# Dilated attention heads over keys and queries sorted by residue class, and halo scores in two parts, in one inference step on eight cores

### Which function is being tuned?

```python
DILATED_BRANCHES = ((128, 1), (512, 4), (2048, 16))
def dilated_branch_prompt(q, k, v, window, dil, slopes):
    # Query t reads positions t - j*dil for j = 0..window//dil.
    ...
    dist = qi + Q_BLOCK - ki
    valid = (dist >= 0) & (dist <= n_units) & (blk * Q_BLOCK - Q_BLOCK + ki >= 0)
    bias = -slopes[:, None, None] * (dist * dil).astype(jnp.float32)
    s = jnp.where(valid[:, None], s + bias, NEG_INF)
...
def fox_prompt(q, k, v, logf):          # over all keys up to the query
    s = s + ci.transpose(0, 2, 3, 1)[..., None] - c_key[:, :, :, None, :]   # c = cumsum(log f)
    s = jnp.where(key_pos[None, :] <= q_pos[:, None], s, NEG_INF)
```

### What does the change do?

The host sorts the prompt's keys: positions 0 to 511 of a core's rolled sequence by residue modulo 4 (four tiles of 128 keys, one per class), 512 to 767 likewise (two tiles with two classes each), and the last 256 stay in order. The core's own queries of the dilated heads are sorted by class when they are evacuated, so 32 queries share a class. A dilated head then scores, for each class, the 128 early keys of the class, the 128-key tile that holds its middle keys, and for all queries the last 256: 512 columns in place of 1024. Bias tables of two such heads fit into one load, so twelve tables are loaded in place of sixteen. Since keys are no longer in order, the forget sums are sorted back before the cumulative sum and by class after it. Besides, `sum_forgets` moves behind the second query job, the scores of a pair after the first dilated one wait for fewer bias units, the halo's scores of the first five key blocks move ahead of the last key job, and the steps around them are reordered.

```diff
+PAIRS_A = HEADS // 2
+FAR = SEQ - 2 * P
+B_KEYS = 4 * P
+B_COLS = [(0, 32), (32, 64), (64, 97), (97, HALO + OWN)]
 KEY_BLOCKS = 2 + 4
 UNITS = 2 * HEADS
 TABLES = 10
+TABLE_LOADS = HEADS + HEADS // 2
...
-    table_of = lambda u: table_at(u % TABLES)
+    load_of = lambda u: u if u < HEADS else HEADS + (u - HEADS) // 2
+    table_of = lambda u: table_at(load_of(u) % TABLES) if u < HEADS else \
+        table_at(load_of(u) % TABLES)[:, u % 2 * B_KEYS:(u % 2 + 1) * B_KEYS]
...
-    by_act = lambda u, e: not (u % 2 and e)
-    turns = [(0, 0), (0, 1), (1, 0), (1, 1), (2, 0), (2, 1), "halo"] + [(u, e) for u in range(3, UNITS) for e in range(2)]
+    by_act = lambda u, e: not (u % 2 and e) if u < HEADS else u % 2 == 0
+    turns = [(u, e) for u in range(4) for e in range(2)] + ["halo"]
+    turns += [(u, e) for u in range(4, HEADS) for e in range(2)] + [(u, 0) for u in range(HEADS, UNITS)]
     turn_at = {t: i for i, t in enumerate(turns)}
-    turn_bank = lambda t: 4 if t == "halo" else 4 + t[1]
+    turn_bank = lambda t: 4 if t == "halo" else 4 + (t[1] if t[0] < HEADS else t[0] % 2)
+    last_turn = lambda u: (u, 1) if u < HEADS else (u, 0)
...
-            ins = copy(probs_t[:, m % 2, 4 * e:4 * e + 4, s, HALO:], bank.rearrange("p (b q) -> p b q", b=4))
+            turned = bank.rearrange("p (b q) -> p b q", b=4)
+            if u < HEADS:
+                ins = copy(probs_t[:, m % 2, 4 * e:4 * e + 4, s, HALO:], turned)
+            else:
+                copy(probs_t[:, m % 2, 0:4, s, 0:96], turned[:, :, 0:96])
+                ins = copy(probs_t[:, m % 2, 0:4, s, 96 + HALO:], turned[:, :, 96:P])
...
-            for u in range(TABLES, UNITS):
+            for u in range(TABLES, TABLE_LOADS):
                 load_bias(u)
-            sp.wait_ge(sem("biased"), TABLES)
+            sp.wait_ge(sem("biased"), UNITS - 4)
...
+                if m < PAIRS_A:
+                    nc.gpsimd.tensor_copy(probs_t[:, m % 2, :, :, 0:HALO], halo_cols(m)).then_inc(sem("halo_put"), 1)
+                    return
+                nc.gpsimd.tensor_copy(probs_t[:, m % 2, 1:4, :, 96:96 + HALO], halo_cols(m)[:, 5:8])\
+                    .then_inc(sem("halo_put"), 1)
+                for q in range(HALO):
+                    nc.gpsimd.tensor_copy(probs_t[:, m % 2, 0, :, 96 + q:97 + q], halo_cols(m)[:, 2 + q, :, q:q + 1])\
+                        .then_inc(sem("halo_put"), 1)
...
+            def score_dilated(m, i):
+
+                banks = [2 * (m % 2) + s for s in range(2)]
+                queries = [qp[half(s), m, HALO:HALO + OWN] for s in range(2)]
+                keys = [kp[half(s), i, 0:SEQ] for s in range(2)]
+                for r in range(4):
+                    own = slice(32 * r, 32 * r + 32)
+                    for s in range(2):
+                        for piece, tile in enumerate((r, 4 + r // 2)):
+                            nc.tensor.matmul(pp[own, banks[s], piece * P:(piece + 1) * P], queries[s][:, own],
+                                             keys[s][:, tile * P:(tile + 1) * P], start=True, stop=True)
+                for s in range(2):
+                    nc.tensor.matmul(pp[:, banks[s], 2 * P:4 * P], queries[s], keys[s][:, FAR:SEQ], start=True, stop=True)\
+                        .then_inc(sem("scored"), 1)
+
             def score(m):
 
                 if m == 0:
                     for n in range(JOBS - 2):
                         if bank_of(n) < 4 and earlier_in_bank(JOBS - 1 - (7 - bank_of(n))) <= n:
                             wait_evacuated(pe, n)
+                elif m <= PAIRS_A:
+                    pe.wait_ge(sem("biased"), 2 * m)
                 else:
-                    pe.wait_ge(sem("biased"), 2 * m)
+                    pe.wait_ge(sem("biased"), 2 * m - 2)
                 i = key_block(m)
+                if m >= PAIRS_A:
+                    score_dilated(m, i)
+                    return
                 for j in range(4):
                     for s in range(2):
...
-            def score_halo():
-
-                wait_evacuated(pe, JOBS - 1)
+            def score_halo(blocks):
+
+                wait_evacuated(pe, JOBS - 1 if KEY_BLOCKS - 1 in blocks else JOBS - 2)
                 pe.wait_ge(sem("halo_built"), 4)
-                for i in range(KEY_BLOCKS):
+                for i in blocks:
                     for c in range(4):
                         last = nc.tensor.matmul(pp[c * 32:(c + 1) * 32, 6, 0:SEQ // 4], q_halo[:, 32 * i:32 * i + 32],
                                                 kp[:, i, c * SEQ // 4:(c + 1) * SEQ // 4], start=(i == 0), stop=(i == KEY_BLOCKS - 1))
-                last.then_inc(sem("halo_scored"), 1)
+                if KEY_BLOCKS - 1 in blocks:
+                    last.then_inc(sem("halo_scored"), 1)
...
-                for e in range(2):
+                for e in range(2 if u < HEADS else 1):
...
-                    for e in range(2):
+                    for e in range(2 if m < PAIRS_A else 1):
...
+                if m < PAIRS_A:
+                    for b in range(8):
+                        for s in range(2):
+                            kv = KV_OF[2 * m + s]
+                            last = nc.tensor.matmul(pp[half(s), 6 + m % 2, 0:HALO + OWN], v_a[:, b, kv * HEAD:(kv + 1) * HEAD],
+                                                    probs_t[:, m % 2, b, s, :], start=(b == 0), stop=(b == 7))
+                else:
+
+                    parts = [(2, 6, (0, HALO + OWN)), (3, 7, (0, HALO + OWN)), (1, 4, (0, 64)), (1, 5, (64, HALO + OWN))]
+                    parts += [(0, r, B_COLS[r]) for r in range(4)]
+                    for n, (b, tile, (c0, c1)) in enumerate(parts):
+                        for s in range(2):
+                            h = 2 * (m - PAIRS_A) + s
+                            last = nc.tensor.matmul(pp[half(s), 6 + m % 2, c0:c1], v_b[:, tile, h * HEAD:(h + 1) * HEAD],
+                                                    probs_t[:, m % 2, b, s, c0:c1], start=(n == 0), stop=(n == len(parts) - 1))
...
+            score_halo(range(KEY_BLOCKS - 1))
             job(JOBS - 1)
             turn(0)
-            score_halo()
+            score_halo(range(KEY_BLOCKS - 1, KEY_BLOCKS))
+            turn(1)
             score(2)
-            turn(1)
             turn(2)
+            turn(3)
             turn_halo()
             score(3)
-            turn(3)
...
-                nc.scalar.copy(mix[:, m, 0:HALO + OWN], pp[:, 6 + m % 2, 0:HALO + OWN]).then_inc(sem("out_read"), 1)
+                out = pp[:, 6 + m % 2, 0:HALO + OWN]
+                if m < PAIRS_A:
+                    nc.scalar.copy(mix[:, m, 0:HALO + OWN], out).then_inc(sem("out_read"), 1)
+                    return
+                by_class = mix[:, m, HALO:HALO + OWN].rearrange("p (j r) -> p r j", r=4)
+                nc.scalar.copy(by_class[:, 0:3, :], out[:, 0:96].rearrange("p (r j) -> p r j", r=3))
+                nc.scalar.copy(mix[:, m, 0:HALO], out[:, 96:96 + HALO])
+                nc.scalar.copy(by_class[:, 3, :], out[:, 96 + HALO:]).then_inc(sem("out_read"), 1)
...
+                else:
+                    nc.vector.tensor_copy(lf_row[:, FAR:SEQ], bank[:, FAR - BANK:BANK])
+                    nc.vector.tensor_copy(in_order(lf_row, BANK, 64), by_class(bank, 0, 64)).then_inc(sem("dve_evac"), 1)
+
...
-                nc.vector.tensor_scalar(forget, sums, -1.0, sum_all[:HEADS, :], ALU.mult, ALU.add).then_inc(sem("forget_scanned"), 1)
+                for first, count in ((0, P), (BANK, 64)):
+                    nc.vector.tensor_scalar(by_class(forget, first, count), in_order(sums, first, count), -1.0, sum_all[:HEADS, :],
+                                            ALU.mult, ALU.add)
+                nc.vector.tensor_scalar(forget[:, FAR:SEQ], sums[:, FAR:SEQ], -1.0, sum_all[:HEADS, :],
+                                        ALU.mult, ALU.add).then_inc(sem("forget_scanned"), 1)
...
+
+                if m < PAIRS_A:
+                    scaled_part(0, T).then_inc(sem("dve_evac"), 1)
+                else:
+                    scaled_part(0, HALO)
+                    scaled_part(HALO + OWN, T)
+                    scaled_part(HALO, HALO + OWN, lambda row: in_order(row, 0, 32)).then_inc(sem("dve_evac"), 1)
...
-                if jobs[n] == ("LT", 0, 0):
+                dve.wait_ge(sem("projected"), n + 1)
...
+                if jobs[n] == ("Q", 1, 0):
                     sum_forgets()
-                elif kind != "LT":
...
             bias_unit(3)
             evacuate(JOBS - 1)
             normalise(2)
+            bias_halo_unit()
+            copied(1, 1)
             normalise(3)
-            bias_halo_unit()
+            normalise_halo()
             bias_unit(4)
-            copied(1, 1)
+            copied(3, 1)
             bias_unit(5)
-            normalise_halo()
             normalise(4)
             normalise(5)
-            copied(3, 1)
             bias_unit(6)
             bias_unit(7)
...
+    keys = key_order()[None, :]
```

(8 more changed lines are left out.)

89 lines of the change are left out of this document (47 added, 42 removed).

### Where does the old version spend its time?

The page is one execution under the profiler, slowest core; times in us unless marked ns, Lnnn a source line. Parts: engine busy times, 40 slices in busy tenths (PEclk is TensorE's granted clock), DMA queues, the critical chain, the costliest instruction groups (busy, mean ns, idle before and its releaser), DMA issues.

```text
span 431.5 us, 8602 instructions; the slowest of 8 cores (426.2 to 431.5 us)
## 1 busy us (share of the span) xinstructions
PE 405.5 (94%) x3539; PEld 382.3 (89%) x3539; DVE 187.8 (44%) x547; ACT 143.7 (33%) x306; POOL 50.9 (12%) x94
## 2 busy tenths in 40 slices
PE   0999999998999999979999899889999999999996
PEld 0999999997999999858788667879999999999886
DVE  1664043046031112676993561177666555100284
ACT  3564646120030000454774234235333333311141
POOL 1320090030100011251201000030000000000030
PEclk9999999999899999988999999999999999999999
DMA  7778733152431169199999822999888888889401
GB/s 185 221 204 281 205 98 92 43 171 66 152 99 57 42 133 277 52 285 275 282 329 346 309 94 72 300 313 335 290 288 284 286 274 266 271 289 296 158 2 51
DMA packets 29750, 87.07 MB, mean 202 GB/s; under 512 B 4052, under 2 KB 11416, under 8 KB 28304
## 3 DMA queue, kind: packets, MB, share of 16 engines
q1 hardware_dynamic: 28128, 77.20, 57.4%
q0 software_dynamic: 1584, 9.34, 7.1%
HBM read 85.03 MB, written 1.49 MB: 200 GB/s over the span
## 4 chain that ended last, share of the span: by engine, by line
PE 83%; DVE 9%; DMA 4%; ACT 1%; issue 1%; SPq 1%; DVEq 0%; ACTq 0%
PE pp L586 31%; PE pp L904 29%; PE pp L678 3%; DMA w_ple<-in_w_ple 3%; PE pp L732 3%; PE pp L706 3%; PE pp L637 3%; DMA w_raw<-in_w_c 2%; PE pp L752 2%; PE pp L611 1%; DVE probs L1376 1%; PE pp L769 1%; DVE sq_sum L1593 1%; PE pp L885 1%; DVE scaled L1600 1%
## 5 line engine op out<-in xcount | busy, mean ns | idle before, releaser
L586 PE MATMUL pp<-w_hi,x_lo 128*128 128x256 f32 (+1 forms) x184 | 52.0, 283 | 0.0
L586 PE MATMUL pp<-w_hi,x_hi 128*128 128x256 f32 (+1 forms) x184 | 51.9, 282 | 0.0
L586 PE MATMUL pp<-w_lo,x_hi 128*128 128x256 f32 (+1 forms) x184 | 51.9, 282 | 0.0
L586 PE MATMUL pp<-x_hi,w_hi 128*128 128x344 f32 (+1 forms) x144 | 47.3, 328 | 2.0 <-DVE qp L1326 2.0
L586 PE MATMUL pp<-x_hi,w_lo 128*128 128x344 f32 (+1 forms) x144 | 46.6, 324 | 0.0
L586 PE MATMUL pp<-x_lo,w_hi 128*128 128x344 f32 (+1 forms) x144 | 46.6, 324 | 0.0
L904 PE MATMUL pp<-xg,table 128*128 128x134 f32 x368 | 43.5, 277 | 0.0
L904 PEld LDWEIGHTS pp<-xg,table 128*128 128x128 f32 x368 | 42.8, 189 | 0.0
L1200 ACT ACTIVATE conv<-up,taps 128x134 f32<-128x134 f32 x44 | 21.7, 498 | 49.3 <-DVE up L1622 49.3
L1073 ACT ACTIVATE probs<-probs,neg_max 128x1024 f32<-128x1024 f32 x16 | 18.4, 1149 | 59.0 <-DVE neg_max L1376 59.0
L586 PEld LDWEIGHTS pp<-w_hi,x_hi 128*128 128x128 f32 x184 | 34.9, 190 | 0.0
(11 more groups left out here) (259 smaller groups left out, 696.9 us busy)
## 6 DMA issues: line engine op xcount, KB each, us to landing
table<-in_w_up SPq DMA_DIRECT2D x22, 512.0 KB, 4.9
tw_l<-in_w_up SPq DMA_DIRECT2D x16, 512.0 KB, 5.1
w_raw<-in_w_kv SPq DMA_DIRECT2D x20, 256.0 KB, 5.2
xn<-in_x_rows SPq DMA_DIRECT2D x8, 512.0 KB, 5.3
table<-forget_rows SPq DMA_DIRECT2D x8, 512.0 KB, 9.2
table<-in_bias_b SPq DMA_DIRECT2D x8, 512.0 KB, 16.0
table<-in_w_down SPq DMA_DIRECT2D x8, 512.0 KB, 4.5
x_raw<-in_x_t SPq DMA_DIRECT2D x7, 514.0 KB, 6.9
```

What stands on the lines that cost most here:

```text
L586: ins = nc.tensor.matmul(out, a[p], b[q], start=first and part == 0, stop=last and part == 2)
```

### How long did it take before?

| | |
|---|---|
| median of 3 timed runs | 431.64 µs (431.61 to 463.71) |
| the profiled execution | 433.33 µs |
| its span, core by core | 429.9, 428.1, 431.5, 427.9, 430.0, 426.2, 427.7, 431.3 µs |
| page of core 2, busy of the span | PE 94%, DVE 44%, ACT 33%, POOL 12% |
| chain that ended last | PE 83%, DVE 9%, DMA 4%, ACT 1%, issue 1%, SPq 1% |
| PE busy tenths in 40 slices | 0999999998999999979999899889999999999996 |
| DMA busy tenths in 40 slices | 7778733152431169199999822999888888889401 |

### What happened to the run time?

Run time went down by 3.0%.

The changed kernel takes **419.96 µs** (median of 5 runs) against 432.18 for the kernel before (5 runs of that set): 12.2 µs less. The ratio is 0.9695 with a 95% interval of 0.967 to 0.972. In some executions the cores of one die run at a lower clock throughout, so the ratios compare only executions without this, and in the profiles of `a_halo_old` and `a_vw_late` the two such cores are left out. The two medians by themselves divide to 0.9717, and the same kernel measured once more gives 0.9704, so a difference of 1 µs between two ratios means little. The forecast was 419.7. The size is right; the steps behind it are not all right, and two misses cancel.

What follows compares the result with a forecast made beforehand. The prediction took TensorE, busy 94% of the span, as the bound: only what it executes or waits for counts. Terms −3.8 − 3.4 − 0.8 − 3.5 + 0 − 0.4 = −11.9 took the median from 431.6 to 419.7 µs, range 415.5 to 425.5.

Steps and rivals of the forecast that it cites:

- Forget sums, −3.8: Query evacuations before the forget sums: 2.0 µs of TensorE idle time and 1.8 of slow key block go.
- Halo, −3.4: Reordered steps around the halo: pair 4's scores start at 196.8 in place of 200.25, 2.4 µs of it clock.
- the clock falls anyway: Rival: 1.5 µs of idle time at 190.3 still lowers the clock, so 2.4 µs come back; 422.1, 13%.
- Pairs 4 to 7, waits and transposes: Dilated softmax pairs: two short waits go, −0.8 µs, and eight units need four transposes for eight, −3.5.
- Scores, 0: Dilated pairs' scores: small matmuls 1.3 µs, 1.93 in all per pair, as before; bounds −2.9 and +5.7 over four pairs.
- The lower bound: Dilated pairs' scores with eight tiles at once: small matmuls 0.57 µs, 1.2 in all per pair; −2.9 over four pairs.
- strictly in program order: Rival: program order holds between tiles, so a dilated pair's scores cost 3.35 µs, +5.7 in all; 425.4, 14%.
- Weighing, −0.4: Dilated pairs' weighing: 32 records at 0.063 µs would make 2.0; 1.82 taken in place of 1.93 per pair.
- What follows: After the dilated pairs: window keys keep 5 of 7 spare µs, the gather's distance hardly changes, later work moves along.
- A late transfer: Rival: the gather misses its 4 µs because it meets the eight weight tiles; 3 µs late, 422.7, 7%.
- a new wait for `kw_t`: Sign of being wrong: TensorE newly waits for the window keys, which were to have 5 µs to spare.
- a slow clock between 186 and 195: Sign of being wrong: a granted clock of 0.50 at 190 to 197, where pair 3's scores were foretold at 1.00.

Runs made afterwards that it cites:

- a_halo_old: Changed kernel with the halo's scores in one piece behind the first transposes and the old order of three engines around them; ratio 0.9719 to the kernel before.
- a_vw_late: Changed kernel with the load of the window's values issued behind that of the window's keys; ratio 0.9722 to the kernel before.
- a_by_half: Changed kernel with a dilated pair's small score matmuls ordered as one row half, then the other, not alternating; the 32 records take 0.64 µs.
- a_narrow_twice: Changed kernel with the four narrow matmul pairs of a dilated pair's weighing done twice; 16 more records add 0.46 µs, 0.029 each.
- a_both_undone: Changed kernel with the forget sums ahead of the queries again and the halo as before, leaving only the dilated part; ratio 0.9803 to the kernel before.
- b_filled: Kernel before, with ten extra identity matmuls where TensorE waits 2.4 µs for ScalarE's copy; ratio 0.9936 to the kernel before.
- a_sums_first: Changed kernel with the forget sums again ahead of the two query evacuations on VectorE; ratio 0.9823 to the kernel before.
- a_combined: Changed kernel with window values loaded behind window keys and five identity matmuls ahead of pair 3's scores; ratio 0.9731 to the kernel before.
- a_ple_first: Changed kernel with five identity matmuls ahead of pair 3's scores and w_ple loaded ahead of four feed-forward tiles; ratio 0.9686 to the kernel before.

### Why was the prediction right, and where it was wrong?

**Forget sums, −3.8: right.** 3.4 by the stretch, 3.2 by the run of this part alone. The wait is gone and the block is at 11.28. The 1.8 µs for the clock were charged to every core; they fall due on six of eight.

**Halo, −3.4: right in mechanism, too large in the end.** TensorE waits 1.38 µs where 1.5 was worked out, and where the clock stays full, stretch 2 is 3.4 shorter (31.6 → 28.2). The rival "the clock falls anyway" was put down as an alternative to the forecast; in fact both happen in one execution, on different cores, mostly 1.6 µs apart. And the slowest core's time doesn't show this term: undoing the part moves the ratio by +1.0 µs in one pair of runs and by −0.9 in the other.

**Pairs 4 to 7, waits and transposes: right.** A unit's four transposes take 0.59 where 0.6 or 0.44 was foretold.

**Scores, 0: the failed term.** "I take 1.3 for the small ones, nearer to the lower rows, 1.93 in all" was mis-sized: 0.64 + 0.63 = 1.27 µs a pair, 2.6 µs in four pairs. The lower bound was the right end: the records of `score_past` at half their price. The margin between 0.57 and 1.3 stood for records that wait behind others of their own tile, and `a_by_half` shows that a second order of them costs nothing either. The Trainium skill, "TensorE: Matmul & The Clock Gate", Part 3, has matmuls start and end strictly in program order; by that rule a pair would have cost 3.35, and the measured 1.27 rules it out for tiles that don't overlap.

**Weighing, −0.4: mis-sized likewise.** "32 columns move over a stationary tile of 128, a record takes 0.126; half the tile makes 0.063" charged every record with its stationary tile. Measured: 1.27 µs from its start to the next group's (219.03 to 220.30) where 1.82 was taken and 1.93 stood before, 2.6 µs in four pairs. `a_narrow_twice` prices a narrow record at 0.029.

These two make 2.6 + 2.2 = 4.8 µs beyond the forecast; stretch 3 shows 9.1 − 4.7 = 4.4.

**"What follows" was the failed step the other way.** The prediction gave the window keys 16.8 µs from issue to demand, 11.8 for the transfer and 5 to spare. On core 1 the demand comes at 222.2 (224.27 − 2.09), 14.6 after the issue, and the transfer takes 16.6 (the chain above). The gather of `k_c`, whose slack the prediction had kept, lands 13.4 µs after its issue where the earlier trace rows had 10.9, and nobody waits for it; the late one is the last gather of `v_c`, which the prediction didn't look at: 11.5 µs now, 6.1 in the kernel before. TensorE reaches these places some 15 µs earlier, and the page counts 85.0 MB of transfers, 2 MB fewer than before. The prediction took the slack as a distance that shrinks only by what TensorE saves beside a fixed duration. The duration wasn't fixed: with the engines full from the gathers on, a load waits behind what is already queued. `a_both_undone` shows that the 9 µs of pairs 4 to 7 alone didn't bring this about (the keys in 10.4 to 12.8 µs); with the halo part in addition the keys took 12.4 to 16.8. The two megabytes of tables that go are worth 6 µs of a full stretch at the 318 and 343 GB/s of the windows above and don't make up for it. Those rows lie just under the limit that the Trainium skill gives for one core's share of the memory, about 358 GB/s ("DMA: Bandwidth & Descriptors", Specifications); over the 5 µs from 200 to 205 the same core shows 364, slightly more. A late transfer was named as a rival (3 µs, 7%), for another gather; it came beside the larger saving. Two of the signs that the prediction named for being wrong did come: a new wait for `kw_t`, on four of eight cores, and a slow clock between 186 and 195, on the other four.

For the slowest cores of the two profiled executions, core 2 before and core 1 after, the sum is: stretch 1 −4.3 (158.4 to 154.1), stretch 2 −3.7 (31.9 to 28.2), stretch 3 −9.1, stretch 4 +5.3, and 1.1 less ahead of stretch 1, which is no part of the change: −12.9, the difference of their spans. The size was right by two misses of opposite sign, which is luck.

### What carries over to other kernels?

When a change shortens one engine's work in a stretch where the transfer engines are full, don't keep the durations of the transfers: add up what has to pass before each is awaited, and look whether the engines still fall idle at some point ahead of it. Here the part that shortens a stretch by 9 µs left them that slack, and alone it is worth 8.5 µs; the 2.8 µs of the halo's stretch on top of it came with late transfers and aren't seen in the time. Once the slack is gone, the order of the loads decides only who waits, as three runs here show. And charge a fall of the clock by the share of cores that showed it, with the slowest core in mind, since what spares seven cores spares nobody.

### What did the runs show of the hardware?

- Thirty-two records of 128 columns on eight 64 × 32 tiles take 0.64 µs, in two different orders of the tiles: 0.020 each. The Trainium skill, "TensorE: Matmul & The Clock Gate", Part 1 ("Wait — 56ns, not 53.3ns?"), has consecutive matmuls start no closer than about 25 ns; over eight tiles these rows lie below that, at 0.020.
- A record of 32 moving columns over a 64-column stationary tile adds 0.029 µs.
- Whether the granted clock falls behind an idle spell isn't fixed by its length here. Behind 1.4 µs it fell on 7 of 16 cores (changed kernel, two executions), partly on other cores the second time; with the five further profiles that keep this wait, on 28 of 54. Behind 2.0 µs (forget sums, before and `b_filled`) it fell on 13 of 16, behind 3.1 µs at the same place (`a_sums_first`, `a_both_undone`) also on 13 of 16, and behind 2.4 µs with short gaps next to it (halo as before, four profiles) on 30 of 30. It cost 1.6 µs behind the 1.4 (once 2.9), 1.5 behind the 2.0 and 2.5 behind the 2.4 (`b_filled`). With the spell filled by matmuls on the identity, no core showed slow scores behind it, neither at 2.4 µs (`b_filled`) nor at 1.4 (`a_combined`, `a_ple_first`).
